# Side work of the attention heads in other slots, and the block exchange split nine to seven

## The chip, the core and the metric

One Trainium2 core runs the whole kernel as one program. Its engines have queues of their own and meet through semaphores: TensorE (PE) multiplies matrices, VectorE (DVE) and ScalarE (ACT) work on elements, GpSimd (POOL) here only issues DMAs, and the first queue (SyncE, SP) issues DMAs and nothing else. ScalarE too has a DMA queue. The metric is the device time of one execution in microseconds (us).

## The reference

Two layers over 512 latent tokens with 2048 channels and 256 context tokens, all in float32, cut to what matters here:

```python
def windowed_attention(q, k, v, k_ctx, v_ctx, sink):      # 12 query heads, 4 key heads, blocks of 128 queries
    def attend_block(args):
        s_win = einsum('bqkgd,bjkd->bkgqj', qn, kw) * scale   # the block and its two neighbours, masked
        s_ctx = einsum('bqkgd,bjkd->bkgqj', qn, k_ctx) * scale
        p = softmax(concatenate([sink_logits, s_ctx, s_win], axis=-1))
        return p_ctx @ v_ctx + p_win @ vw

def attn_fourier_layer(x, ctx, ...):
    h = rmsnorm(x, norm_g) * (1.0 + scale) + shift        # and hc from ctx
    q, k, v, f, z = split(h @ w_in, SPLIT0)
    q, k = apply_rope(q, cos, sin), apply_rope(k, cos, sin)
    y = concatenate([windowed_attention(...), fourier_mix(f, w_f)], axis=-1)
    return x + gate * ((y * silu(z)) @ w_out)

def pool_layer(x, ...):
    h = rmsnorm(x, norm_g) * (1.0 + scale) + shift
    u, z = split(h @ w_in)
    return x + gate * ((multiscale_pool(u, w_grp, layer_scale) * silu(z)) @ w_out)

# output: rmsnorm(pool_layer(attn_fourier_layer(x, ...)))
```

## The kernel before

Activations lie transposed, channels on partitions: `main` holds 16 tiles of 128 channels by 512 tokens. To keep float32 accuracy at the speed of a shorter format, every operand of a large product is split into a rounded part (`_hi`, made by ScalarE) and the rest (`_lo`, made by VectorE), and each product is three matmuls. The weights stream in as units of 256 rows by 512 columns (512 KB each) through four raw slots; ScalarE makes `w_hi` of a unit (L554), VectorE `w_lo` (L985), and TensorE spends 24 matmuls on it. Eight units are a group of 512 output channels. The groups come in the order keys, values, Fourier channels, three of queries, four of gates z (G_Z), four of the output projection (G_O), and then the second layer.

The attention runs beside the four groups of z, one key head (with its three query heads) beside each group. A head is written out by hand as 16 slots, k = 0 to 15, on each engine; tables say in which slot a piece of work stands in each engine's program. The engines run their programs strictly in that order. In a head there are 12 steps, 3 for each of the 4 blocks of 128 queries:

- TensorE makes a step's scores; VectorE takes the masked maximum (`maximum`, L1278), ScalarE the exponential (`exponent`, L755), and VectorE transposes blocks of 32 by 32 of it into `cond_row` (`turn_blocks`, L1288; "turned").
- When the three steps of a block are turned (slots 2, 5, 8 and 11), the block is exchanged: 16 DMAs move 32 partitions each from `cond_row` to `modchunk`, so that keys lie on the partitions. `POOL_MOVES` go through GpSimd's queue (L528) and the others, `SP_MOVES`, through the first queue (L444). After its moves the first queue stores the inverse row sums to DRAM (L449) and, a slot or two later, fetches them back onto all partitions (L456).
- ScalarE makes `pt_hi` of the landed block (slots 4, 7, 10, 13; L765), VectorE `pt_lo` one slot later (L1301), TensorE multiplies with the values (`attend`, slots 6, 9, 12, 15), and VectorE scales the product by the inverse sums into `main` (`block_out`, L1310).
- `pt_hi` and the first turn of the next block wait until all 16 moves have landed. A block's moves wait until the block before has its `pt_lo`, and it has to be turned.
- `q_hi` and `q_lo` (L670, L1251) of the next block's queries are made in slots 2, 5 and 8.

Between these the filler of TensorE is the z group's units, 32 bank steps of six matmuls of 128 by 512, dealt out by `BANK_STEPS`. Side work of VectorE and ScalarE in the heads: in heads 0 and 1 the rotation of two late query tiles each (`last_swap` on ScalarE, L659, begins in slots 1 and 7; `rotate_part` on VectorE has three steps, L1074, L1076 and L1078); in head 3 the splits of `main` tiles 0 to 7 for the output projection, in pairs (`split`, L576 and L1064), and the reload of x, whose tiles are then added to the projection's results: `reload_x` (L741) loads a quarter, 1 MB, through ScalarE's DMA queue over the four tiles just split. The last quarters follow in the first group of G_O. Of that group the fourth bank of the first unit waits for the last `block_out`.

Of the kernel before, what the change touches and what calls it, by code (L numbers as in the profile page):

```python
# [131 lines left out]
SLOTS = 16  # L132
UNIT_SLOTS = (2, 4, 6, 8, 10, 12, 13)
QUERY_SLOTS = (2, 5, 8)
PAIR_SLOTS = (4, 7, 10, 13)
BANK_STEPS = (2,) * 11 + (3, 3, 2, 2, 0)
assert sum(BANK_STEPS) == GROUP * HALVES and len(BANK_STEPS) == SLOTS

# [1 line left out]
HIGH_SLOTS = (4, 7, 10, 13)  # L140
LOW_SLOTS = (5, 8, 11, 14)
ROW_SLOTS = (4, 7, 10, 13)
POOL_MOVES = [(a, (a + x) % 4) for a in range(4) for x in range(2)]
SP_MOVES = [(a, j) for j in range(4) for a in range(4) if (a, j) not in POOL_MOVES]
NEXT_KEYS, NEXT_SCORES = 12, 14
SWAP_SLOTS = (1, 7)
# [48 lines left out]
def build(nc, mod0, weights, modb, cond_in, xT, ctxT, vectors, wf, final_in, ident_in, masks_in, rope_in, dft_tok_in,  # L195
          dft_ch_in, edges_in, outT, inverse_scratch, row_scratch):
    with ExitStack() as whole:
# [128 lines left out]
        def block_source(n, a, j):  # L326

            return block_runs(n, cond_row)[a * QUADRANT:(a + 1) * QUADRANT, j]

        def block_target(n, a, j):  # L330

            return block_runs(n, chunk_flat)[j * QUADRANT:(j + 1) * QUADRANT, a]

        def moves_landed(eng, b):

            eng.wait_ge(pt_landed, 16 * len(SP_MOVES) * (b + 1))
            eng.wait_ge(pt_landed_pool, 16 * len(POOL_MOVES) * (b + 1))

# [152 lines left out]
        def _(pool):  # L491
# [31 lines left out]
            for b in range(KV_HEADS * BLOCKS):  # L523
                pool.wait_ge(turned, (b + 1) * GQA)
                if b:
                    pool.wait_ge(pt_ready, b * GQA)
                for a, j in POOL_MOVES:
                    pool.dma_start(block_target(b % BLOCKS, a, j), block_source(b % BLOCKS, a, j)).then_inc(pt_landed_pool, 16)  # L528
# [9 lines left out]
        def _(act):  # L538
# [130 lines left out]
            def piece(dst, src):  # L669
                nc.scalar.activation(dst, src, ACT.Identity).then_inc(piece_hi, 1)  # L670
# [80 lines left out]
            def exponent(i, k):  # L751

                width, b = score_width(k), i * BLOCKS + k // GQA
                act.wait_ge(negmax_ready, i * STEPS + (k + 1))
                nc.scalar.activation(probs[k % 2][:, 0:width], probs[k % 2][:, 0:width], ACT.Exp,  # L755
                                     bias=stat[:, 1, k % 2:k % 2 + 1], scale=-1.0,
                                     accum_out=rowsum[:, b % 2, k % GQA:k % GQA + 1]).then_inc(exp_done, 1)
# [19 lines left out]
            def attention(i):  # L777

                first, last = i == 0, i == KV_HEADS - 1
                for k in range(SLOTS):  # L780
                    if k == 1:
                        if not first:
                            act.wait_ge(pv_done, i * BLOCKS)
                        piece(v_hi[:, 0:BLOCKS], values[:, :, i * P:(i + 1) * P])
                        piece(v_hi[:, BLOCKS:], values_c[:, :, i * P:(i + 1) * P])
                    if k in QUERY_SLOTS:
                        n = QUERY_SLOTS.index(k) + 1
                        if n >= 2:
                            act.wait_ge(scores_done, i * STEPS + GQA * (n - 1))
                        piece(q_hi[:, n % 2], main[:, i * GQA + FG:(i + 1) * GQA + FG, n * P:(n + 1) * P])  # L790
                    if k < STEPS and (k or first):
                        exponent(i, k)
                    if k < STEPS - 1 and k % GQA != 1:
                        place_sink(i, k + 1)
                    if k in UNIT_SLOTS:
                        hi(i + G_Z, UNIT_SLOTS.index(k) + 2)
                    if k in HIGH_SLOTS:
                        turned_hi(i, HIGH_SLOTS.index(k))
                    if k < STEPS - 1 and k % GQA == 1:
                        place_sink(i, k + 1)  # L800
                    if i < 2:
                        last_swap(i, k)
                    if last and k in PAIR_SLOTS:
                        for t in (2 * PAIR_SLOTS.index(k), 2 * PAIR_SLOTS.index(k) + 1):
                            split(H_MIX0 + t, main[:, t], h_hi[:, t])
                    if last and k == 9:
                        reload_x(0)
                    if k == NEXT_KEYS and not last:
                        act.wait_ge(scores_done, (i + 1) * STEPS)
                        if i:  # L810
                            act.wait_ge(roped, 3 * GROUP + 2 * i)
                        keys_and_first_queries(i + 1)
                        place_sink(i + 1, 0)
                    if k == NEXT_SCORES and not last:
                        act.wait_ge(turned, (i + 1) * STEPS)
                        tanh_bank(i + B_Z, i * GROUP + T_MIX0, 0)
                        exponent(i + 1, 0)
                if last:
                    reload_x(1)
                    act.wait_ge(bank_done, (B_Z + GROUP) * GROUP)  # L820
                    hi(i + G_Z, HALVES + 1)
                    act.wait_ge(turned, (i + 1) * STEPS)
                    for m in range(GROUP):
                        tanh_bank(i + B_Z, i * GROUP + T_MIX0, m)
                else:
                    for m in range(1, GROUP):
                        tanh_bank(i + B_Z, i * GROUP + T_MIX0, m)
                    hi(i + G_Z, HALVES + 1)
# [5 lines left out]
            for i in range(KV_HEADS):  # L834
                attention(i)
# [139 lines left out]
        def _(dve):  # L975
# [338 lines left out]
            def attention(i):  # L1314

                first, last = i == 0, i == KV_HEADS - 1
                for k in range(SLOTS):
                    if k < STEPS and (k or first):
                        maximum(i, k)
                    if k in QUERY_SLOTS:  # L1320
                        n = QUERY_SLOTS.index(k) + 1
                        piece(i * PIECES + (5 + n), q_lo[:, n % 2],
                              main[:, i * GQA + FG:(i + 1) * GQA + FG, n * P:(n + 1) * P], q_hi[:, n % 2])
                    if k == NEXT_SCORES and not last:
                        maximum(i + 1, 0)
                    if k in LOW_SLOTS:
                        turned_lo(i, LOW_SLOTS.index(k))
                    if k == 1:
                        piece(i * PIECES + 4, v_lo[:, 0:BLOCKS], values[:, :, i * P:(i + 1) * P], v_hi[:, 0:BLOCKS])
                        piece(i * PIECES + 5, v_lo[:, BLOCKS:], values_c[:, :, i * P:(i + 1) * P], v_hi[:, BLOCKS:])  # L1330
                    if k < STEPS and k % GQA == GQA - 1:
                        turn_blocks(i, k)
                    if k < STEPS and k % GQA == GQA - 1:
                        invert_sums(i, k // GQA)
                    if k in UNIT_SLOTS:
                        lo(i + G_Z, UNIT_SLOTS.index(k) + 2)
                    if k < STEPS and k % GQA == 1:
                        if k > 1 or first:
                            turn_blocks(i, k - 1)
                        turn_blocks(i, k)  # L1340
                    if k in BLOCK_SLOTS:
                        block_out(i, BLOCK_SLOTS.index(k))
                    if last and k in PAIR_SLOTS:
                        for t in (2 * PAIR_SLOTS.index(k), 2 * PAIR_SLOTS.index(k) + 1):
                            split(H_MIX0 + t, main[:, t], h_hi[:, t], h_lo[:, t])
                    if i < 2:
                        for x, slot in enumerate(SWAP_SLOTS):
                            tile = 3 * GROUP + 2 * i + x
                            for turn in {slot + 2: (0,), slot + 3: (1, 2)}.get(k, ()):
                                rotate_part(tile, main[:, tile], scratch[:], turn)  # L1350
                    if k == NEXT_KEYS and not last:
                        keys_and_first_queries(i + 1)
                    if k == NEXT_SCORES and not last:
                        dve.wait_ge(y_done, i * BLOCKS + (BLOCKS - 1))
                        gate_tile(i, 0)
                        turn_blocks(i + 1, 0)
                        gate_tile(i, 1)
                dve.wait_ge(y_done, (i + 1) * BLOCKS)
                if last:
                    lo(i + G_Z, HALVES + 1)  # L1360
                    for m in range(GROUP):
                        gate_tile(i, m)
                else:
                    gate_tile(i, 2)
                    gate_tile(i, 3)
                    lo(i + G_Z, HALVES + 1)
# [725 lines left out]
```

## Time and profile before

| | us |
|---|---|
| median of 3 runs | 1423.58 |
| lowest and highest of them | 1418.85, 1424.37 |
| the profiled execution's own time | 1417.44 |
| its span, first to last instruction | 1415.6 |
| TensorE busy | 1373.7 |
| VectorE busy | 858.5 |
| ScalarE busy | 513.7 |
| mean granted TensorE clock | 0.996 |

The profiled execution is a run of its own, shorter than all three timed ones; durations below come from it. The second part of the page shows the span in 40 slices of 35.4 us, the busy share in tenths:

```profile
PE   5999999999999999998999999999999999999998
DVE  6545646556777676766646685677666334474434
ACT  5323422244555544444222342112363223333332
DMA  9996567556645556356766656256523233365323
```

The heads fill slices 11 to 19 (384 to 660 us). PE is L1595 throughout, the line of the helper that issues every matmul, so its groups are told apart by their tiles. A busy TensorE row counts overlapping matmuls, whose ends are modelled; its waits stand in brackets in the rows in order of time. The chain of work that ended last passes through the exchanges from 540 us on and is TensorE alone afterwards.

### The profile page before, as it was taken

The page shows a single profiled execution, that of the slowest core. Times are in us where ns is not written, and L with a number is a line of the kernel's source. Part 1 is how long each engine was busy: PE and PEld are TensorE (multiplying, and loading weights), DVE is VectorE, ACT ScalarE, POOL GpSimd, SP SyncE. Part 2 cuts the span into 40 slices and gives each one's busy share as a digit, 9 for nine tenths or more (in the row PEclk, how much of TensorE's full clock was granted, in tenths as well). Part 3 has the DMA queues.
Part 4 walks back from the last instruction along what each step waited for, and adds up shares of the span by engine and source line. Part 5 has one row for each costly group of instructions (what it writes and reads, how often), then busy time and mean ns, then how long its engine had stood idle before and what let it go on. Part 6 is the DMA issues. An engine that isn't in the chain of part 4 may idle for free.

```text
span 1415.6 us, 19050 instructions
## 1 busy us (share of the span) xinstructions
PE 1373.7 (97%) x7258; PEld 1146.2 (81%) x7258; DVE 858.5 (61%) x1295; ACT 513.7 (36%) x766; POOL 137.6 (10%) x273
## 2 busy tenths in 40 slices
PE   5999999999999999998999999999999999999998
PEld 3788888888888888776888888888888888887888
DVE  6545646556777676766646685677666334474434
ACT  5323422244555544444222342112363223333332
POOL 0001111011021322221100101000000000010000
PEclk9999999999999999999999999999999999999999
DMA  9996567556645556356766656256523233365323
GB/s 385 407 393 240 182 209 254 189 187 207 191 112 131 135 124 148 101 157 184 275 190 190 195 183 213 91 166 192 178 90 104 91 103 91 106 202 182 113 90 120
DMA packets 79170, 251.20 MB, mean 177 GB/s; under 512 B 13792, under 2 KB 20976, under 8 KB 77680
## 3 DMA queue, kind: packets, MB, share of 16 engines
q1 hardware_dynamic: 53376, 164.48, 36.4%
q0 software_dynamic: 24032, 80.47, 18.1%
q10 hardware_dynamic: 1680, 5.10, 1.0%
q8 instruction: 57, 0.93, 0.3%
q14 instruction: 25, 0.20, 0.0%
HBM read 231.63 MB, written 4.23 MB: 167 GB/s over the span
## 4 chain that ended last, share of the span: by engine, by line
PE 53%; DVE 3%; ACT 1%; DMA 1%; SPq 1%; issue 1%; POOL 0%; ACTq 0%; DVEq 0%
PE ps L1595 53%; DMA modchunk<-cond_row 1%; SPq L444 1%; DVE pt_lo L1301 1%; ACT pt_hi L765 1%; DVE cond_row L1288 0%; DVE w_lo L985 0%; DVE h_lo L1064 0%; POOL modchunk L528 0%; PE ps L1943 0%; ACT w_hi L554 0%; ACT main L929 0%; DVE tmp L1111 0%; DVE tmp L1278 0%; DVE modchunk L991 0%
## 5 line engine op out<-in xcount | busy, mean ns | idle before, releaser
L1595 PE MATMUL ps<-h_hi,w_hi 128*128 128x512 f32 x1592 | 621.3, 390 | 2.0 <-DVE h_lo L1066 1.0
L1595 PE MATMUL ps<-h_hi,w_lo 128*128 128x512 f32 x1592 | 618.4, 388 | 0.0
L1595 PE MATMUL ps<-h_lo,w_hi 128*128 128x512 f32 x1592 | 618.2, 388 | 0.0
L985 DVE TENSOR_TENSOR w_lo<-raw,w_hi 128x1024 fp32r<-128x1024 f32 x206 | 251.9, 1223 | 397.7 <-ACT w_hi L554 397.2
L554 ACT CAST w_hi<-raw 128x1024 fp32r<-128x1024 f32 x206 | 215.8, 1048 | 618.1 <-PE ps L1595 618.0
L1595 PEld LDWEIGHTS ps<-h_hi,w_hi 128*128 128x128 f32 x1592 | 299.1, 188 | 65.3 <-issue 5.3
L1595 PEld LDWEIGHTS ps<-h_hi,w_lo 128*128 128x128 f32 x1592 | 298.9, 188 | 62.4
L1595 PEld LDWEIGHTS ps<-h_lo,w_hi 128*128 128x128 f32 x1592 | 299.0, 188 | 58.4
L991 DVE CUSTOM_DVE_ANT_0 modchunk<-modchunk,cond_row 128x1024 f32<-128x1024 f32 x128 | 154.5, 1220 | 18.6 <-DMA modchunk<-in_modb 18.3
L493 POOL DMA_DIRECT2D modchunk<-in_modb x128 | 67.7, 529 | 829.0 <-DVE modacc L991 801.0
L528 POOL DMA_DIRECT2D modchunk<-cond_row x128 | 62.6, 497 | 209.6 <-DVE cond_row L1288 205.8
L755 ACT ACTIVATE tmp<-tmp,stat 128x513 f32<-128x513 f32 (+1 forms) x24 | 18.7, 780 | 49.9 <-DVE stat L1278 49.9
L1595 PE MATMUL ps<-k_hi,q_hi 128*128 128x256 f32 (+1 forms) x96 | 29.7, 309 | 7.3 <-DVE q_lo L1251 7.2
L1595 PE MATMUL ps<-pt_hi,v_hi 128*128 128x384 f32 x72 | 26.6, 370 | 10.0 <-DVE pt_lo L1301 10.0
L1595 PE MATMUL ps<-raw,kvmem 128*32 128x128 f32 x512 | 18.8, 293 | 16.1 <-DMA raw<-in_mod 16.0
L755 ACT ACTIVATE kvmem<-kvmem,stat 128x513 f32<-128x513 f32 (+1 forms) x24 | 18.7, 778 | 40.0 <-DVE stat L1278 40.0
L1301 DVE TENSOR_TENSOR pt_lo<-modchunk,pt_hi 128x1536 fp32r<-128x1536 f32 (+1 forms) x16 | 31.2, 1953 | 0.0
L1595 PEld LDWEIGHTS ps<-raw,kvmem 128*32 128x32 f32 x512 | 14.0, 116 | 20.0 <-issue 16.1
L765 ACT CAST pt_hi<-modchunk 128x1536 fp32r<-128x1536 f32 (+1 forms) x16 | 26.2, 1635 | 9.9 <-DMA modchunk<-cond_row 9.9
L1595 PE MATMUL ps<-k_hi,q_lo 128*128 128x256 f32 (+1 forms) x96 | 28.7, 299 | 0.0
L1595 PEld LDWEIGHTS ps<-k_hi,q_hi 128*128 128x128 f32 x96 | 18.1, 188 | 12.8 <-DVE q_lo L1251 10.1
L1595 PE MATMUL ps<-k_lo,q_hi 128*128 128x256 f32 (+1 forms) x96 | 28.4, 296 | 0.0
(230 smaller groups left out, 1369.5 us busy)
## 6 DMA issues: line engine op xcount, KB each, us to landing
raw<-in_weights SPq DMA_DIRECT2D x208, 512.0 KB, 3.6
modchunk<-in_modb POOLq DMA_DIRECT2D x128, 512.0 KB, 4.6
raw<-in_mod SPq DMA_DIRECT2D x32, 512.0 KB, 9.4
modchunk<-in_mod SPq DMA_DIRECT2D x16, 512.0 KB, 7.4
cond_row<-in_mod SPq DMA_DIRECT2D x16, 512.0 KB, 9.0
main<-in_xT SPq DMA_DIRECT2D x4, 1024.0 KB, 8.4
main<-in_xT ACTq DMA_DIRECT2D x4, 1024.0 KB, 7.1
out<-pooled SPq DMA_DIRECT2D x16, 256.0 KB, 2.1
```

The costliest lines, as they stand in the source:

```text
L444: sp.dma_start(block_target(n, a, j), block_source(n, a, j)).then_inc(pt_landed, 16)
L493: pool.dma_start(modchunk[:, slot], src).then_inc(chunk_landed[slot], 16)
L528: pool.dma_start(block_target(b % BLOCKS, a, j), block_source(b % BLOCKS, a, j)).then_inc(pt_landed_pool, 16)
L554: nc.scalar.copy(last_hi[j - HALVES] if last else w_hi[:, j % 2], src).then_inc(hi_ready, 1)
L755: nc.scalar.activation(probs[k % 2][:, 0:width], probs[k % 2][:, 0:width], ACT.Exp, bias=stat[:, 1, k % 2:k % 2 + 1], scale=-1.0, accum_ou ...
L765: nc.scalar.copy(whole_turned(n, pt_hi), whole_landed(n)).then_inc(pt_hi_ready, GQA)
L985: nc.vector.tensor_tensor(low, src, high.bitcast(F32), ALU.subtract).then_inc(lo_ready, 1)
L991: nc.vector.tensor_tensor_reduce(out=modchunk[:, half], in0=modchunk[:, half], in1=cond_row[:, half * (D // 2):(half + 1) * (D // 2)], sca ...
L1301: nc.vector.tensor_tensor(whole_turned(n, pt_lo), whole_landed(n), whole_turned(n, pt_hi).bitcast(F32), ALU.subtract).then_inc(pt_ready, GQA)
L1595: return nc.tensor.matmul(out, lhsT, rhs, start=start, stop=stop, skip_group_check=True)
```

## The change

Four things change. The pairs of splits in the last head move one slot earlier (3, 6, 9, 12 instead of 4, 7, 10, 13), on ScalarE and VectorE. The reload of x's first quarter moves from slot 9 to slot 13 of that head, behind `pt_hi` of the last block. The second and third step of each rotation in heads 0 and 1 move into the slot of the first. Of the 16 moves of an exchange GpSimd issues seven instead of eight, in another order, and the first queue nine.

```diff
-PAIR_SLOTS = (4, 7, 10, 13)
+PAIR_SLOTS = (3, 6, 9, 12)
...
-POOL_MOVES = [(a, (a + x) % 4) for a in range(4) for x in range(2)]
+POOL_MOVES = [(a, (a + x) % 4) for x in range(2) for a in range(4) if a + 4 * x < 7]
...
-                    if last and k == 9:
+                    if last and k == HIGH_SLOTS[-1]:
                         reload_x(0)
...
                             tile = 3 * GROUP + 2 * i + x
-                            for turn in {slot + 2: (0,), slot + 3: (1, 2)}.get(k, ()):
+                            for turn in {slot + 2: (0, 1, 2)}.get(k, ()):
                                 rotate_part(tile, main[:, tile], scratch[:], turn)
```

VectorE in slots 3 to 5 of head 0 (L1074, L1076 and L1078 are the rotation, L1278 the maximum, L1288 the turns):

```order
 L1074 TENSOR_TENSOR scratch<-scratch,rope 128x512
-L1278 ISA kvmem,stat<-ps,masks,kvmem 128x640
-L1278 ISA stat 128x1
-L985 TENSOR_TENSOR w_lo<-raw,w_hi 128x1024
-L1288 STREAM_TRANSPOSE cond_row<-tmp 128x20x32
-L1288 STREAM_TRANSPOSE cond_row<-kvmem 128x20x32
 L1076 TENSOR_TENSOR main<-main,rope 128x512
 L1078 TENSOR_TENSOR main<-main,scratch 128x512
+L1278 ISA kvmem,stat<-ps,masks,kvmem 128x640
+L1278 ISA stat 128x1
+L985 TENSOR_TENSOR w_lo<-raw,w_hi 128x1024
+L1288 STREAM_TRANSPOSE cond_row<-tmp 128x20x32
+L1288 STREAM_TRANSPOSE cond_row<-kvmem 128x20x32
 L1278 ISA tmp,stat<-ps,masks,tmp 128x640
```

The rotation's last two steps stand ahead of the maximum of step 4, the weight unit and the two turns, and no longer behind them. The same happens at slot 10 and in head 1.

VectorE in slots 3 to 5 of head 3, where L1064 is the pair of `h_lo`:

```order
-L1278 ISA kvmem,stat<-ps,masks,kvmem 128x640
-L1278 ISA stat 128x1
-L985 TENSOR_TENSOR w_lo<-raw,w_hi 128x1024
-L1288 STREAM_TRANSPOSE cond_row<-tmp 128x20x32
-L1288 STREAM_TRANSPOSE cond_row<-kvmem 128x20x32
 L1064 TENSOR_TENSOR h_lo<-main,h_hi 128x512 x2
+L1278 ISA kvmem,stat<-ps,masks,kvmem 128x640
+L1278 ISA stat 128x1
+L985 TENSOR_TENSOR w_lo<-raw,w_hi 128x1024
+L1288 STREAM_TRANSPOSE cond_row<-tmp 128x20x32
+L1288 STREAM_TRANSPOSE cond_row<-kvmem 128x20x32
```

The pair stands ahead of the same five instructions. ScalarE at the end of head 3, before (L741 is the reload of x, L576 the pair of `h_hi`, L765 `pt_hi`):

```order
284 L755 ACTIVATE tmp,rowsum<-tmp,stat 128x513
285 L748 COPY kvmem<-vec 128x1
286 L741 DMA main<-in_xT 128x2048
287 L755 ACTIVATE kvmem,rowsum<-kvmem,stat 128x513
288 L554 CAST w_hi<-raw 128x1024
289 L765 CAST pt_hi<-modchunk 128x1920
...
294 L765 CAST pt_hi<-modchunk 128x1536
295 L576 CAST h_hi<-main 128x512 x2
296 L741 DMA main<-in_xT 128x2048
```

and now:

```order
284 L755 ACTIVATE tmp,rowsum<-tmp,stat 128x513
285 L748 COPY kvmem<-vec 128x1
286 L576 CAST h_hi<-main 128x512 x2
287 L755 ACTIVATE kvmem,rowsum<-kvmem,stat 128x513
288 L554 CAST w_hi<-raw 128x1024
289 L765 CAST pt_hi<-modchunk 128x1920
...
293 L576 CAST h_hi<-main 128x512 x2
294 L554 CAST w_hi<-raw 128x1024
295 L765 CAST pt_hi<-modchunk 128x1536
296 L741 DMA main<-in_xT 128x2048 x2
```

Both quarters of x now stand one behind the other after the last `pt_hi`, and the two pairs of splits a slot ahead of theirs. TensorE's order is the same.

## Rows read from the trace of the kernel before

**Rows 1.** The page, part 1: busy us of each engine.
```profile
PE 1373.7 (97%) x7258; PEld 1146.2 (81%) x7258; DVE 858.5 (61%) x1295; ACT 513.7 (36%) x766; POOL 137.6 (10%) x273
```

**Rows 2.** Stretches: busy us (instructions) per engine, clock, DMA share, GB/s.
```profile
595.00:670.00 75.00, 66.42 (x312) 56.70 (x311) 48.10 (x71) 34.68 (x62) 17.28 (x35) 0.95 0.60 170
...
800.00:1000.00 200.00, 200.00 (x884) 165.64 (x883) 141.94 (x207) 54.23 (x62) 15.34 (x29) 1.00 0.55 173
```

**Rows 3.** TensorE in time: start, us, operation, [idle before <- releaser].
```profile
406.21 0.45 PE L1595 MATMUL ps<-k_hi,q_hi 128*128 128x384 f32 x1 [1.97 <-DVE q_lo L1251]
...
435.92 0.44 PE L1595 MATMUL ps<-pt_hi,v_hi 128*128 128x384 f32 x1 [0.41 <-DVE pt_lo L1301]
...
538.00 0.44 PE L1595 MATMUL ps<-k_hi,q_hi 128*128 128x384 f32 x1 [0.64 <-DVE q_lo L1251]
...
570.41 0.69 PE L1595 MATMUL ps<-pt_hi,v_hi 128*128 128x384 f32 x1 [3.30 <-DVE pt_lo L1301]
...
608.64 0.45 PE L1595 MATMUL ps<-k_hi,q_hi 128*128 128x384 f32 x1 [2.02 <-DVE q_lo L1251]
...
622.63 0.39 PE L1595 MATMUL ps<-k_hi,q_hi 128*128 128x256 f32 x1 [0.65 <-DVE q_lo L1251]
...
643.88 0.69 PE L1595 MATMUL ps<-pt_hi,v_hi 128*128 128x384 f32 x1 [5.26 <-DVE pt_lo L1301]
...
657.68 0.45 PE L1595 MATMUL ps<-pt_hi,v_hi 128*128 128x384 f32 x1 [0.65 <-DVE pt_lo L1301]
```

**Rows 4.** VectorE in time, heads 0 and 3.
```profile
398.05 0.88 DVE L1278 CUSTOM_DVE_ANT_0 kvmem<-ps,masks,kvmem 128x640 f32<-128x640 f32 x1 [1.98 <-PE ps L1595]
...
403.50 0.65 DVE L1076 TENSOR_TENSOR main<-main,rope 128x512 f32<-128x512 f32 x1
...
404.19 0.69 DVE L1078 TENSOR_TENSOR main<-main,scratch 128x512 f32<-128x512 f32 x1
...
418.86 0.56 DVE L1251 TENSOR_TENSOR q_lo<-main,q_hi 128x384 fp32r<-128x384 f32 x1 [0.81 <-ACT q_hi L670]
...
606.02 1.30 DVE L1064 TENSOR_TENSOR h_lo<-main,h_hi 128x512 fp32r<-128x512 f32 x2
...
637.37 0.71 DVE L1288 STREAM_TRANSPOSE cond_row<-tmp 128x512 f32<-128x512 f32 x1 [3.66 <-DMA modchunk<-cond_row]
...
660.10 0.67 DVE L1310 TENSOR_TENSOR main<-ps,kvmem 128x384 f32<-128x384 f32 x1 [2.47 <-PE ps L1595]
...
669.65 1.22 DVE L985 TENSOR_TENSOR w_lo<-raw,w_hi 128x1024 fp32r<-128x1024 f32 x1
```

**Rows 5.** ScalarE's loads of x (ACTq) in time, head 3.
```profile
627.29 0.35 ACTq L741 DMA_DIRECT2D main<-in_xT  x1
...
655.99 0.33 ACTq L741 DMA_DIRECT2D main<-in_xT  x1
```

**Rows 6.** Waits, 370 to 670: us in total, times, longest.
```profile
ACT pt_hi L765 <- DMA modchunk<-cond_row: 9.9, 4, 4.9
```

**Rows 7.** Issues: KB, us to landing; of 615, 629.7, all, 653.9 us.
```profile
modchunk<-cond_row SPq DMA_DIRECT2D x2, 60.0 KB, 2.2
...
modchunk<-cond_row SPq DMA_DIRECT2D x2, 60.0 KB, 6.5
...
kvmem<-inverses SPq DMA_DIRECT2D x16, 192.0 KB, 4.5
...
kvmem<-inverses SPq DMA_DIRECT2D x1, 192.0 KB, 5.5
```

**Rows 8.** Stretch after TensorE's longest wait, as rows 2.
```profile
643.88:648.60 4.72, 4.72 (x15) 4.72 (x16) 1.74 (x3) 0.00 (x0) 3.86 (x8) 0.51 0.42 109
```

**Rows 9.** First queue (SPq) in time, last exchange of head 3.
```profile
644.47 4.96 SPq L444 DMA_DIRECT2D modchunk<-cond_row  x8
...
653.95 0.32 SPq L456 DMA_DIRECT2D kvmem<-inverses  x1
```

**Rows 10.** GpSimd in time, third exchange of head 2.
```profile
559.12 1.47 POOL L528 DMA_DIRECT2D modchunk<-cond_row  x3 [3.13 <-issue]
```

## The prediction

> **What bounds the kernel now.** I read the page's first part, then the stretches with the granted clock, then TensorE's waits in order of time, and last the queues. TensorE is busy 97% of the span [rows 1]. From 800 to 1000 us it has no idle time, 884 matmuls in 200 us, so 0.226 us each; from 595 to 670 it is busy 66.4 of 75 us at a clock of 0.95 [rows 2]. So only waits of TensorE can be won, and those that this change can touch lie in the four heads (384 to 660 us). In them each block of 128 queries goes round one loop: VectorE turns the probabilities, sixteen small transfers exchange them between partitions, ScalarE rounds them (pt_hi), VectorE takes the rest (pt_lo) and turns the next block. TensorE fills the time with weight units and waits only where the loop comes later than its fillers last. The waits [rows 3]: 1.97 us in head 0 for q_lo of slot 5, 0.41 for pt_lo of slot 11 (head 1 repeats both); in head 2 only 0.64 in the same slot 5, and 3.30 at 570.41; in head 3 2.02, 0.65, 5.26 and 0.65. That is 17.3 us in all with head 1.
>
> **The rotations (heads 0 and 1).** The second and third step of a rotation, 0.65 and 0.69 us on VectorE, 1.33 together, stand between the turns of slot 4 and the maximum of slot 5 [rows 4], hence ahead of q_lo, for which TensorE waits 1.97. They go into slot 3, where VectorE sits idle for 1.98 us before the maximum of slot 4 [rows 4]: hidden. Head 2 is the same slot without a rotation, and waits 0.64 [rows 3]. So 1.33 a head, 2.7 in all. The second rotation moves likewise from slot 10 to 9; the gap there I put at 1 us, so the next maximum is late by 0.3 and pt_lo still comes 1 us earlier: the 0.41 goes twice, 0.8. If the cover of slot 3 were gone, each would cost its 1.3 again.
>
> **The splits (head 3).** A pair of h_lo costs VectorE 1.30 [rows 4] and ScalarE about as much ahead of it. Moved before the turns of the slots they no longer delay q_lo. But unlike the rotation they need ScalarE's exponent and casts first, so they end about 0.5 after the maximum of slot 4 could start; of the 2.02 wait only 1.3 - 0.5 = 0.8 goes. In slot 6 the same pair pushes the maximum and exponent of slot 7 by about 1.1, which leaves 0.6 of the 0.65 of slot 8. In slot 12 it has room, since VectorE waits for TensorE there, and pt_lo of the last block comes earlier by more than its 0.65. Sum 0.8 + 0.6 + 0.65 = 2.05.
>
> **x's first quarter.** The 5.26 us wait is the load of 1 MB that ScalarE issues at 627.29 [rows 5], in the middle of the third exchange: ScalarE waits 4.9 for it, the longest of the four times that pt_hi waits for a landing at all [rows 6], and the exchange's last transfers took 6.5 us to land instead of 2.2 [rows 7]. Moved behind pt_hi of slot 13 it meets no exchange. VectorE was ready to turn at 633.7 and waited 3.66 for the landing [rows 4]; without the 4.3 us it need not wait, even with the exchange 0.6 longer. Without the splits behind the turns (1.3, and about 1 of waiting for ScalarE's half of them) pt_lo then ends some 6.0 earlier than before, and TensorE waited 5.26: the wait goes whole, 5.3. With it goes a loss of clock: TensorE did nothing for 5.26 us and then ran at 0.51, half of 2.4 GHz: 15 matmuls in 4.72 us [rows 8], 0.315 each; the last block's twelve at full clock take 2.2, 0.185 each. 15 x 0.13 = 2.0. Together 7.3.
>
> What is late next? Call T the start of attention on block 2 of the last head (643.88 before). Attention on block 3 then starts at T + 11.1 (657.68 less 0.65 wait less 2.0 clock, from 643.88) and ends at T + 13.3. VectorE's next product (block_out, 660.10) needs the inverse sums, fetched by the first queue 9.48 us after its first move [rows 9]; with one move more and T + 0.4 for that first move, at T + 10.5. A fetch lands in 4.5 us by the median, so at T + 15.0, already 1.7 late: before, the stall had covered it. And now two quarters of x, 2 MB, are issued just ahead of it, at about T + 9. The exchange behind one quarter landed 4.3 later [rows 7]; by that row the fetch lands at T + 19.3, 6.0 late. The fetch of 653.95, with a quarter issued 2 us behind it, took 5.5 [rows 5, 7]: 2.7 late. From block_out to the weight unit that TensorE needs third, VectorE works without a pause from 660.10 to 670.87 [rows 4], and TensorE's two units before it last 48 x 0.226 = 10.9: no slack, so a late block_out comes back one for one. Bounds 1.7 and 6.0; I take the mean of 2.7 and 6.0, 4.4.
>
> By the Trainium skill, DMA: Bandwidth & Descriptors, Queues, rings and completion order, a DMA engine takes turns between the queues that have work, a packet at a time. By that the 192 KB fetch would share with x's queue rather than stand behind it, and be late by little more than its 1.7. The trace speaks against equal turns: the exchange's transfers issued behind x's took 6.5 us for 60 KB. With it the sum below would be about 2.7 lower (a rival).
>
> **Nine to seven.** The first queue needs 0.62 us a move (4.96 for 8) [rows 9], GpSimd 0.49 (1.47 for 3) [rows 10]. So GpSimd's eighth begins 3.4 after its first and the first queue's 4.3: the first queue's is the last to land already. With nine it lands 0.62 later, in all 16 exchanges; GpSimd's end is earlier by 0.49 and waited for by nobody. Where does it show? In the first and last exchange of a head ScalarE or a maximum that waits for TensorE comes later anyway (0 to 0.3, hidden). In the second, in heads 0 and 1, turning and pt_hi start at the landing, and q_lo of slot 8 waits for ScalarE's q_hi [rows 4] behind them: TensorE's loads already hang on it there, so +0.6 twice, 1.2. Head 2, with no side work in that slot, shows no wait there, and head 3 has just won 0.6. The bounds are 0 and 16 x 0.62 = 9.9; 1.2 is what the rows place by place give. Behind the nine moves in the same queue stand the store of the inverse sums, a weight load and the fetch; only the last fetch is waited for, and it is counted.
>
> **Sum.** -2.7 -0.8 -2.05 -7.3 +4.4 +1.2 = -7.2 us. The profiled execution took 1417.44 (span 1415.6), which gives 1410.2. It lies 6.1 under the median of the runs, 1423.58, and the forecast is for such a median: 1416.4, with 1413 to 1420 as this case's own range. What a measurement can tell from no change is about 0.5%, 7.1 us, so the forecast lies on that line.
>
> **Rivals.**
> 1. The fetch isn't held up by x (chance 0.20): its term is 1.7, the sum -9.9, 1413.7. For it: 5.5 us in the one fetch that met a quarter of x. Against it: the exchange's 6.5.
> 2. GpSimd's stop goes too (0.13). At 556 us GpSimd stood still for 3.13 us between its fifth and sixth move [rows 10], which gave the 3.30 wait and 3.5 us at half clock, worth 1.3. With seven moves it may fall elsewhere. 4.6 more, -11.8, 1411.8. Against it: no row says what stopped it, so it may as well stop there again.
> 3. The first queue's ninth move is felt in more places, or the splits gain nothing because ScalarE is late with them (0.15): -7.2 + 3.1 (five more exchanges) + 2.05 = -2, 1421.5.
> 4. Slower (0.07): the first queue becomes the bound of the loop. It decides where pt_hi waits for the landing in every exchange: 9.9 instead of 1.2, and where the waits of 2 us grow past 3.3, after which the rows show half clock, three of them cost 2.0 more each. -7.2 + 8.7 + 6.0 = +7.5, 1431. Against it: before only 4 of 16 pt_hi wait for a landing at all [rows 6].
> 5. The change does next to nothing (0.03): TensorE's waits were those of this one execution, and x's quarter collides as much in its new place.
>
> **Numbers.** Forecast 0.42, rivals 0.20, 0.13, 0.15, 0.07, 0.03. Faster by over 0.5%: half the forecast's 0.42 (0.21), 0.17 of the first and 0.12 of the second, 0.50. Slower 0.07. The rest 0.43. The range takes in the second rival with the first's gain on top (1409) and the third with the longest fetch and 2.0 of half clock behind it (1425): 1408 to 1426.
>
> **What would show it.** In the profile after: q_lo's wait in slot 5 of heads 0 and 1 near 0.64; a wait of about 0.6 in slot 8 of both that was not there; no wait before block 2 of head 3 and clock 1.00 in that stretch; the exchange of 625 landing in 2.3; the fetch of the last inverse sums taking 7 to 9 us and a new wait of TensorE, 3 to 6 us in one or two pieces, at the start of the output projection. A gain above 12 us, or no wait at that start, would make the step on the fetch wrong; a wait of 2 us or more in slot 8 would make nine to seven dearer than I say. Outside 384 to 675 us nothing should change.

## The result, and the profile after

The changed kernel takes 1408.63 us (median of 6 runs, 1405.91 to 1412.57). The kernel before took 1423.97 beside it (6 runs, 1418.85 to 1424.84). The ratio of their runs is 0.9907, 95% interval 0.9888 to 0.9927: 13.2 us faster (10.4 to 15.9; the medians differ by 15.3), where 7.2 was forecast. The direction is right, the size is nearly double, and 1408.63 lies at the low edge of the range. The profiled execution took 1406.85 us (span 1405.2), 10.6 less than the one before. One run of the kernel before, beside e1 to e4, took 5602.72 us and is left out of their ratios.

The page's first part, answering to [rows 1], and the two stretches with clock, answering to [rows 2]:

```profile
PE 1370.2 (98%) x7258; PEld 1142.9 (81%) x7258; DVE 858.2 (61%) x1295; ACT 514.1 (37%) x766; POOL 129.7 (9%) x257
```

```profile
595.00:670.00 75.00, 67.88 (x322) 56.93 (x322) 50.94 (x72) 34.23 (x57) 12.71 (x26) 1.00 0.69 199
800.00:1000.00 200.00, 200.00 (x884) 165.59 (x883) 142.66 (x210) 51.74 (x58) 15.84 (x30) 1.00 0.55 172
```

The second stretch has 884 matmuls in 200 us, as before. The first issues 322 instead of 312, at clock 1.00 instead of 0.95. TensorE's waits in time, from 384 to 675 us, answering to [rows 3]:

```profile
404.79 0.45 PE L1595 MATMUL ps<-k_hi,q_hi 128*128 128x384 f32 x1 [0.64 <-DVE q_lo L1251]
...
484.33 0.39 PE L1595 MATMUL ps<-k_hi,q_hi 128*128 128x256 f32 x1 [1.07 <-DVE q_lo L1251]
...
601.56 0.45 PE L1595 MATMUL ps<-k_hi,q_hi 128*128 128x384 f32 x1 [1.78 <-DVE q_lo L1251]
...
642.62 0.44 PE L1595 MATMUL ps<-pt_hi,v_hi 128*128 128x384 f32 x1 [0.84 <-DVE pt_lo L1301]
650.50 0.50 PE L1595 MATMUL ps<-h_hi,w_hi 128*128 128x512 f32 x1 [1.42 <-DVE main L1310]
660.69 0.47 PE L1595 MATMUL ps<-h_hi,w_hi 128*128 128x512 f32 x1 [3.03 <-DVE w_lo L985]
```

Slot 5 of heads 0 and 1 waits 0.64 instead of 1.97. Slot 8 of these heads has new waits (0.55, not shown, and 1.07). The 3.30 of head 2 and the 5.26 of head 3, before its block 2, are gone. The row at 642.62 is the start of block 3 of head 3: it waits 0.84 where 0.65 stood. 1.78 stands in head 3 instead of 2.02, and two new waits, 1.42 and 3.03, stand at the start of the output projection. With 0.64 in head 2 and 0.26 more the waits come to 10.9 us; before they were 17.3.

VectorE's maximum of slot 4 in head 0, ahead of which it now idles 0.67 instead of 1.98 us; the two releasers of the new waits at the output projection, also on VectorE; and the last exchange behind which they stand (first queue, ScalarE's loads), answering to [rows 4, 5, 9]:

```profile
397.96 0.88 DVE L1278 CUSTOM_DVE_ANT_0 kvmem<-ps,masks,kvmem 128x640 f32<-128x640 f32 x1 [0.67 <-PE ps L1595]
...
649.79 0.66 DVE L1310 TENSOR_TENSOR main<-ps,kvmem 128x384 f32<-128x384 f32 x1 [7.22 <-DMA kvmem<-inverses]
...
659.33 1.22 DVE L985 TENSOR_TENSOR w_lo<-raw,w_hi 128x1024 fp32r<-128x1024 f32 x1
```

```profile
630.64 5.59 SPq L444 DMA_DIRECT2D modchunk<-cond_row  x9
...
640.25 0.32 SPq L456 DMA_DIRECT2D kvmem<-inverses  x1
```

```profile
639.25 0.82 ACTq L741 DMA_DIRECT2D main<-in_xT  x2
```

Both quarters of x leave at 639.25, one microsecond ahead of the fetch of the last inverse sums. VectorE stands 7.22 us for that fetch. The landings (KB each, us to landing) of the loads issued from 638 to 642 us, and of the last exchange's moves, answering to [rows 7]:

```profile
main<-in_xT ACTq DMA_DIRECT2D x2, 1024.0 KB, 9.2
...
kvmem<-inverses SPq DMA_DIRECT2D x1, 192.0 KB, 9.4
...
modchunk<-cond_row SPq DMA_DIRECT2D x9, 48.0 KB, 3.7
```

And GpSimd in the first exchange of head 3, which answers to [rows 10]:

```profile
589.17 0.50 POOL L528 DMA_DIRECT2D modchunk<-cond_row  x1 [20.93 <-DVE cond_row L1288]
592.35 2.93 POOL L528 DMA_DIRECT2D modchunk<-cond_row  x6 [2.69 <-issue]
```

The stop that stood between the fifth and the sixth move of head 2's third exchange is now behind the first move of head 3's first.

### The profile page after: what moved, and what is told of

Same layout as the page of the kernel before. It is cut to its first block, busy times and chain, and to the rows that moved or that the text cites. A ratio compares the mean times of both kernels' runs of the same rounds, so it can differ in the third digit from the quotient of the medians.

```text
span 1405.2 us, 19050 instructions
## 1 busy us (share of the span) xinstructions
PE 1370.2 (98%) x7258; PEld 1142.9 (81%) x7258; DVE 858.2 (61%) x1295; ACT 514.1 (37%) x766; POOL 129.7 (9%) x257
## 4 chain that ended last, share of the span: by engine, by line
PE 51%; DVE 3%; DMA 2%; SPq 1%; ACT 1%; issue 1%; POOL 0%; ACTq 0%; DVEq 0%
PE ps L1595 51%; SPq L444 1%; DMA modchunk<-cond_row 1%; DMA kvmem<-inverses 1%; DVE pt_lo L1301 1%; DVE w_lo L985 1%; ACT pt_hi L765 0%; DVE cond_row L1288 0%; DVE tmp L1111 0%; DMA inverses<-inverse 0%; DVE main L1115 0%; PE ps L1943 0%; ACT w_hi L554 0%; POOL modchunk L528 0%; ACT main L929 0%
## 5 line engine op out<-in xcount | busy, mean ns | idle before, releaser
L528 POOL DMA_DIRECT2D modchunk<-cond_row x112 | 54.8, 497 | 203.3 <-DVE cond_row L1288 200.1
L1595 PE MATMUL ps<-raw,kvmem 128*32 128x128 f32 x512 | 18.8, 293 | 15.9 <-DMA raw<-in_mod 15.7
L765 ACT CAST pt_hi<-modchunk 128x1536 fp32r<-128x1536 f32 (+1 forms) x16 | 26.2, 1638 | 8.5 <-DMA modchunk<-cond_row 7.3
```

The source lines that it names most:

```text
L765: nc.scalar.copy(whole_turned(n, pt_hi), whole_landed(n)).then_inc(pt_hi_ready, GQA)
L1595: return nc.tensor.matmul(out, lhsT, rhs, start=start, stop=stop, skip_group_check=True)
```

## The experiments

The four parts were run one at a time, then the stop, then what the runs pointed to. A ratio is always to the runs of the kernel before in the same session (medians 1421.81, 1421.64 and 1421.08 in the three), and "less" is read from it unless medians are named; for few runs it can differ from the quotient of the medians by a microsecond or two.

**e1_reload: x's quarter alone.**

```diff
-                    if last and k == 9:
+                    if last and k == HIGH_SLOTS[-1]:
```

> Only x's first quarter moves to slot 13; all else as before. Theory of the forecast: the collision goes, but the splits still stand behind the turns, so of the 5.26 us wait before block 2 of head 3 about 1.5 stays (3.7 go), no half clock follows (2.0), and the last fetch of the inverse sums is late by 2 to 3: net -3, with a new wait of TensorE at the start of the output projection of about 2.5. Rival: the quarter of x collides as much in its new place, net 0 or slower.

1419.17 us, ratio 0.9976 (0.9964 to 0.9988), 3.4 us less. TensorE before block 2 of head 3, and at the start of the output projection:

```profile
642.59 0.45 PE L1595 MATMUL ps<-pt_hi,v_hi 128*128 128x384 f32 x1 [0.59 <-DVE pt_lo L1301]
...
671.46 0.47 PE L1595 MATMUL ps<-h_hi,w_hi 128*128 128x512 f32 x1 [3.03 <-DVE w_lo L985]
```

The collision's wait before block 2 goes from 5.26 to 0.59, where 1.5 was expected to stay. The late fetch comes in its place: VectorE stands 5.95 us for it, TensorE then 3.03 with half clock behind. (A wait of 1.01, 0.65 before, stands ahead of block 3; its releaser is `pt_lo` and not the fetch.) The 2.9 that the prediction gave to this part and its late fetch lies within the interval.

**e2_moves: nine to seven alone.**

```diff
-POOL_MOVES = [(a, (a + x) % 4) for a in range(4) for x in range(2)]
+POOL_MOVES = [(a, (a + x) % 4) for x in range(2) for a in range(4) if a + 4 * x < 7]
```

> Only the exchange is dealt nine to seven. Theory: the landing of each exchange is 0.6 later, which TensorE feels in slot 8 of heads 0 and 1 (0.55 to 1.07 each in the profile of the change) and little elsewhere, but GpSimd's stop of 3.13 us, which came after its 152nd DMA of the program in both profiles, moves from the third exchange of head 2 to the first of head 3 and takes the 3.30 us wait and 1.3 of half clock with it: net -2.5. Rival: the stop is a chance event that the split doesn't touch, then net +1.2 or more.

1419.14 us, ratio 0.9985 (0.9974 to 0.9996), 2.1 us less, where the prediction had 1.2 more. GpSimd in the first exchange of head 3:

```profile
596.97 0.50 POOL L528 DMA_DIRECT2D modchunk<-cond_row  x1 [21.10 <-DVE cond_row L1288]
600.16 2.93 POOL L528 DMA_DIRECT2D modchunk<-cond_row  x6 [2.69 <-issue]
```

The third exchange of head 2 has no stop and TensorE no wait of 3.30 there. In head 3, slot 5 waits 3.44 instead of 2.02, with half clock behind it. So the stop now costs head 3 1.4 us more of waiting and the half clock, where it cost head 2 3.30 us and half clock.

**e3_pairs: the splits alone.**

```diff
-PAIR_SLOTS = (4, 7, 10, 13)
+PAIR_SLOTS = (3, 6, 9, 12)
```

> Only the pairs of splits move. Theory: waits of head 3 of 2.02 and 0.65 shrink by 0.8 and 0.6, the collision's wait of 5.26 by about 2.3, the last of 0.65 goes: net -4.3. Rival: ScalarE is late with the pairs and nothing but 0.65 is won.

1418.79 us, ratio 0.9973 (0.9961 to 0.9984), 3.8 us less. Slot 5 of head 3 waits 1.03 instead of 2.02 and slot 8 no longer, as the prediction has it (0.8 and 0.6). But the wait before block 2 also falls, from 5.26 to 3.57:

```profile
610.83 0.44 PE L1595 MATMUL ps<-k_hi,q_hi 128*128 128x384 f32 x1 [1.03 <-DVE q_lo L1251]
...
643.77 0.44 PE L1595 MATMUL ps<-pt_hi,v_hi 128*128 128x384 f32 x1 [3.57 <-DVE pt_lo L1301]
```

Alone, the splits take a part of a wait that x's move takes whole. The four gains can't simply be added. At the start of the output projection a new wait stands, 1.96 us for `w_lo` with half clock behind it, since VectorE waits 5.13 us for the last fetch here too.

**e4_rotations: the rotations alone.**

```diff
-for turn in {slot + 2: (0,), slot + 3: (1, 2)}.get(k, ()):
+for turn in {slot + 2: (0, 1, 2)}.get(k, ()):
```

> Only the rotation's last steps move. Theory: the 1.97 us waits of slot 5 in heads 0 and 1 fall to 0.64 and the 0.41 of slot 11 go: net -3.5. Rival: the later maximum of slot 4 gives it back, net 0.

1416.31 us (4 runs), ratio 0.9951 (0.9933 to 0.9969), 7.0 us less (the medians differ by 5.5), where the sum has 3.5. The wait of slot 5 is what was forecast:

```profile
406.36 0.44 PE L1595 MATMUL ps<-k_hi,q_hi 128*128 128x384 f32 x1 [0.64 <-DVE q_lo L1251]
```

Not all of the 3.5 shows in this profile: in slot 8 of head 1 a wait of 0.96 stands that before did not have. What else, then, did the wait of 1.97 cost? The profile of before showed nothing behind it, but its time of 1417.44 lies under every timed run of that kernel. So it was profiled again.

**e8_before_again: the kernel before, unchanged.**

> The kernel before, unchanged, for a second profile of it. Theory C (the median of before lies 6 us above its first profile because the waits of 1.97 us in heads 0 and 1 are followed by half clock in most executions and were not in the profiled one): a profile near the median of 1422 shows one or more stretches of 3.41 us at half clock just behind 1.97 waits, as those of two single parts did. Theory D (the difference lies outside the heads): no half clock before 560 us in it, and a span that is longer elsewhere. Ratio 1.000.

1422.3 us, ratio 1.0006 (0.9994 to 1.0018). The profiled execution has a span of 1418.6, 3.0 longer. Its slot 5 of head 0, then the 4 us that follow it, and the same 4 us in the first profile of before (stretch, then busy us and instructions of TensorE, its loads, VectorE, ScalarE and GpSimd, then the clock):

```profile
406.11 0.61 PE L1595 MATMUL ps<-k_hi,q_hi 128*128 128x384 f32 x1 [1.97 <-DVE q_lo L1251]
```

```profile
406.11:410.11 4.00, 4.00 (x13) 3.53 (x14) 3.21 (x5) 1.27 (x5) 1.34 (x3) 0.57 0.44 159
```

```profile
406.21:410.21 4.00, 4.00 (x22) 3.74 (x23) 3.21 (x5) 1.27 (x5) 1.34 (x3) 1.00 0.32 110
```

The same wait of 1.97, and behind it 13 matmuls at a clock of 0.57 in one execution, 22 at 1.00 in the other. Nine matmuls fewer at 4.00/22 = 0.182 each are 1.6 us, and head 1 shows the same: 3.2 for both, the 3.0 of the span. Over the six profiles that have rotations in the old place (before, e1, e2, e3, e5, e8) there are twelve such waits, and seven have half clock behind them. No wait of 0.64 in these slots has it. So the forecast's term for the rotations is about right for the profiled execution, and short by up to 3.2 for the median; at seven of twelve it is 1.9 (an estimate). 3.5 and 1.9 are 5.4, inside e4's interval (4.4 to 9.5).

**e5_stop_between and e6_after_stop_between: is the stop a count of GpSimd's DMAs?** In e5, on the kernel before (in e6, on the changed kernel, with two pieces instead of six):

```diff
-pool.dma_start(masks[:].rearrange("p a n -> p (a n)"), masks_in).then_inc(attn_landed, 16)
+for j in range(6):
+    part = slice(j, j + 1 if j < 5 else MASK_TILES)
+    pool.dma_start(masks[:, part].rearrange("p a n -> p (a n)"),
+                   masks_in[:, part.start * P:part.stop * P]).then_inc(attn_landed, 16)
```

> The kernel before, with the load of the causal masks cut in six pieces: GpSimd issues five more DMAs in all, the same bytes, and nothing of the change is in it. Theory A (GpSimd's stop of 3.13 us comes after a fixed number of its DMAs, 152 of the program in every trace so far): it now falls after 80 moves instead of 85, between two exchanges of head 2, where nobody waits; the wait of 3.30 us at 570 us and the half clock behind it (3.41 us at half, so 1.7) are gone: 5.0 us less, ratio about 0.9965. Theory B (the stop belongs to the place in the program, the third exchange of head 2, whatever was issued before): the wait stays, ratio 1.000.

> The changed kernel with the masks' load cut in two pieces: one more DMA of GpSimd. Theory A (count of DMAs): the stop falls between the last exchange of head 2 and the first of head 3, and the wait of 1.78 us at 601.6 falls to the 1.2 or less that the rotations leave there: 0 to 1.2 us less than the changed kernel, a time near 0.9905 of the kernel before. Theory B (stop bound to its place): the wait of 1.78 stays.

e5: 1421.21 us, ratio 1.0004 (0.9994 to 1.0014). e6: 1411.38, ratio 0.9932 (0.9915 to 0.9948). The theory of a count of all its DMAs fell: with five more of them the stop stands where it stood.

```profile
562.02 1.47 POOL L531 DMA_DIRECT2D modchunk<-cond_row  x3 [3.17 <-issue]
```

e6 is then in effect the changed kernel again. In terms of moves alone, though, the old place (10 exchanges of eight and 5 more) and the new one (12 of seven and 1 more) are both behind GpSimd's 85th move.

**e7_eight_eight: the changed kernel with eight to eight** (and six pieces of the masks, as in e5).

> The changed kernel with the moves dealt out eight to eight again and the masks' load cut in six, so that GpSimd's stop again falls between two exchanges; against the changed kernel with the stop between two exchanges it differs in the nine to seven alone. If nine to seven itself costs what the waits before block 8 of heads 0 and 1 show (0.55 and 1.07 in the changed kernel), those go and this one is 1.0 to 1.6 us faster. If these waits come from the rotations and not from the ninth move (one of 0.96 stood there with the rotations alone), they stay and the two are equal within 0.5 us.

1411.88 us (4 runs), ratio 0.9931 (0.9915 to 0.9948), the same as e6. The premise that the stop falls between exchanges failed: it stands behind the 85th move again, in head 2, where TensorE now waits 4.13 us.

```profile
555.76 1.47 POOL L531 DMA_DIRECT2D modchunk<-cond_row  x3 [3.18 <-issue]
```

Slot 8 shows no wait in head 0 and 0.65 in head 1, against 0.53 and 1.22 in e6: the ninth move costs 0.5 and 0.6 there, near the 0.6 each of the prediction. The 0.65 that is left in head 1 is not the ninth move's: e4 has 0.96 there with eight to eight. Against this cost, nine to seven takes the stop out of head 2. Between the two deals the times can't tell a difference; the profiles differ by 3.3 us of span in favour of nine to seven, which one execution each doesn't prove.

**e9 to e12: the fetch and the stop, with the changed kernel beside them.** e9 is the changed kernel. e10 reloads the first two quarters of x behind the last block:

```diff
-                    if last and k == HIGH_SLOTS[-1]:
-                        reload_x(0)
...
-                    reload_x(1)
...
             hi(G_O, 2)
+            reload_x(0)
+            reload_x(1)
```

e11 gives GpSimd an eighth move in the very first exchange only:

```diff
+SWAPPED = (3, 0)
...
-                for a, j in POOL_MOVES:
+                for a, j in POOL_MOVES + [SWAPPED] * (b == 0):
```

e12 has both.

> The changed kernel, unchanged, as the measure for the three beside it and for a second profile. Ratio to the kernel before 0.991 as the first time. GpSimd's stop after its 85th move again, in the first exchange of head 3, and the wait of 1.42 to 2.9 and the wait for w_lo of 1.5 to 3.0 at the start of the output projection again, with the last fetch of an inverse block in flight for 9.5 us.

> The changed kernel with the first two quarters of x reloaded behind the exponents and casts of head 3, at the start of the output projection, so that none of them is in flight beside the last exchange or the last fetch. Theory A (the fetch is late because x's two loads share the DMA engines with it): the fetch lands in about 4.5 us instead of 9.5, TensorE's waits of 1.42 and 3.03 fall to 0.5 or less in all: 4 us less than the changed kernel, ratio about 0.988. Theory B (the output projection's start waits anyway for VectorE's 16 sums and w_lo, whatever the fetch does): 1 us less or nothing. What it could cost: if x is then late for the residual additions, a new wait there.

> The changed kernel with one move of the very first exchange given to GpSimd (eight to eight there, nine to seven in the 15 others). Theory A' (GpSimd's stop of about 3 us comes behind its 85th move, as in all ten profiles so far, whatever else it issued before): the 85th is now the last move of head 2's last exchange, the stop falls between two exchanges, and the first exchange of head 3 is issued without it (seven moves on end, x7); TensorE's wait of 1.78 at 601.6 falls to 1.2 or less and none of half clock can follow it: 0.6 to 2 us less than the changed kernel. Theory B' (the stop is bound to something else that fell on the 85th move by chance): it stays in an exchange.

> The two edits before together, the version that the runs so far point to: the gains add, 4.6 to 6 us less than the changed kernel, ratio to the kernel before about 0.987. If the two quarters' reload costs anything later, less.

| run | us, median | ratio to before | interval |
|---|---|---|---|
| e9 changed kernel | 1410.68 | 0.9929 | 0.9916 to 0.9942 |
| e10 x late | 1405.08 | 0.9886 | 0.9871 to 0.9900 |
| e11 uneven deal | 1409.89 | 0.9918 | 0.9905 to 0.9930 |
| e12 both | 1404.24 | 0.9890 | 0.9873 to 0.9907 |

The fetch, issued beside x's two quarters in e9 and without them in e10 (landings), and VectorE's product behind it in e9 and e10:

```profile
main<-in_xT ACTq DMA_DIRECT2D x2, 1024.0 KB, 10.9
...
kvmem<-inverses SPq DMA_DIRECT2D x1, 192.0 KB, 10.7
```

```profile
kvmem<-inverses SPq DMA_DIRECT2D x1, 192.0 KB, 4.8
```

```profile
653.46 0.66 DVE L1310 TENSOR_TENSOR main<-ps,kvmem 128x384 f32<-128x384 f32 x1 [10.28 <-DMA kvmem<-inverses]
```

```profile
650.20 0.67 DVE L1309 TENSOR_TENSOR main<-ps,kvmem 128x384 f32<-128x384 f32 x1 [4.01 <-PE ps L1594]
```

Without x beside it the fetch lands in 4.8 instead of 10.7, VectorE waits for TensorE and no longer for the fetch, and TensorE's waits at the start of the output projection (4.05 and 1.49 in e9) are gone: the medians differ by 5.6, where 4 was expected. The late x shows in no new wait: from 670 us on TensorE waits 0.9 and 0.2 us in e10, as it does in the changed kernel.

But e10's profile has a wait of another kind, ahead of block 3, where e9 has none, and half clock behind it. ScalarE's `pt_hi` stands 3.10 us there for the last exchange, with no x in flight (VectorE's `pt_lo` follows, then TensorE):

```profile
642.85 1.48 ACT L765 CAST pt_hi<-modchunk 128x1536 fp32r<-128x1536 f32 x1 [3.10 <-DMA modchunk<-cond_row]
...
646.24 0.45 PE L1594 MATMUL ps<-pt_hi,v_hi 128*128 128x384 f32 x1 [2.19 <-DVE pt_lo L1300]
```

So block 3 came late, which gave the fetch time. e12 doesn't have this, and it also settles another rival, GpSimd's load of 1 MB (`cond_row<-row`), which is in flight beside the fetch in the changed kernel too (issued at 642.86, the fetch at 640.25). In e12 the fetch leaves at the same 640.25 and that load even sooner, and the fetch lands in 5.5:

```profile
641.89 0.57 POOL L532 DMA_DIRECT2D cond_row<-row  x1 [7.95 <-DVE pt_lo L1302]
...
kvmem<-inverses SPq DMA_DIRECT2D x1, 192.0 KB, 5.5
```

VectorE still waits for it (4.26), and TensorE 1.85 us for `w_lo` behind that: about the 1.7 that the prediction gave to a fetch that no x holds up.

In the Trainium skill (DMA: Bandwidth & Descriptors, Queues, rings and completion order) a DMA engine takes turns between its queues, a packet at a time. What the trace shows is that 192 KB on the first queue needed as long as 2 MB issued just ahead on ScalarE's, so the rule gave this fetch no protection. How the engines shared out their packets was not read from any row.

The first queue and GpSimd in e11, first exchange of head 3, and GpSimd in e9:

```profile
589.51 5.59 SPq L446 DMA_DIRECT2D modchunk<-cond_row  x9
```

```profile
591.87 3.43 POOL L530 DMA_DIRECT2D modchunk<-cond_row  x7 [23.15 <-issue]
```

```profile
589.75 0.50 POOL L528 DMA_DIRECT2D modchunk<-cond_row  x1 [20.73 <-DVE cond_row L1288]
592.94 2.94 POOL L528 DMA_DIRECT2D modchunk<-cond_row  x6 [2.69 <-issue]
```

One move more, in the very first exchange, puts the stop between two exchanges, as the theory of a count of moves has it. But it isn't spent while GpSimd stands idle there. Both queues wait for the same turn; the first queue's moves start at 589.51 as in e9 (589.49), GpSimd's at 591.87 instead of 589.75, and released by nothing that the profile shows. The stop is taken when the 86th move is due, after its wait. That is 2.1 us late instead of 2.7, and all seven behind it: GpSimd's last move is issued by 595.3 instead of 595.9, and TensorE's wait in slot 5 of head 3 is 1.06 instead of 2.02. So the half of the expectation that hides the stop failed. (This profiled execution was e11's slowest, with a wait of 2.04 and half clock ahead of block 2 that e9 and e12 don't have.) e11's time (medians 0.8 apart from e9) says nothing: e6 and e9, in effect the changed kernel, gave 1411.38 and 1410.68, and its first measurement 1408.63.

e12 is the version that beats both kernels, with e10, from which it can't be told apart: 1404.24 us, 15.6 less than before by the ratio. e12 takes the uneven deal along, but its gain is the late x. From 384 to 675 us it issues 1393 matmuls where the changed kernel issued 1376 (1363 in e9) and before 1332, at full clock:

```profile
384.00:675.00 291.00, 283.22 (x1393) 241.66 (x1392) 211.09 (x325) 147.18 (x273) 58.69 (x119) 1.00 0.61 153
```

## Why the prediction was right in direction and half the size

Each part alone, beside its term in the sum:

| part | term | alone, us | from its interval |
|---|---|---|---|
| x's quarter with the late fetch | -7.3 + 4.4 = -2.9 | -3.4 | -5.1 to -1.7 |
| rotations | -3.5 | -7.0 | -9.5 to -4.4 |
| splits | -2.05 | -3.8 | -5.5 to -2.3 |
| nine to seven | +1.2 | -2.1 | -3.7 to -0.6 |
| the four added | -7.2 | -16.3 | |
| the four together, measured | | -13.2 | -15.9 to -10.4 |

- **The rotations: a mis-sized term.** The waits did as forecast, 1.97 to 0.64 and 0.41 to nothing, twice. What the sum left out is the half clock that follows such a wait in seven cases of twelve. The profiled execution of before had none, and the prediction carried its sum over to a median 6.1 us higher without asking where those 6.1 stood. Half of them (3.0 of span, e8 against before) stood behind the very waits that the rotations' move shortens.
- **Nine to seven: a term with the wrong sign.** The ninth move costs what was said: 0.5 to 0.6 in slot 8 of heads 0 and 1 (e7 against e6). The failed step is that GpSimd's stop was taken to stay. The prediction had its moving as the second rival (0.13), worth 4.6; alone the part measured 3.3 less than its term. In the changed kernel the stop stands in head 3 and leaves a wait of 1.78; in e9 and e6, the same kernel in effect, it is 2.02 and 2.66, with half clock behind both.
- **The splits: right where they were counted, in the main** (1.03 left of 2.02, slot 8 gone). The wait ahead of block 3 goes in e3, e6 and e9, but 0.84 stands there in the first profile of the changed kernel. Alone they take 1.7 more out of x's wait, which the changed kernel loses anyway; e3's profile gives 3.4 back at the output projection, so its 3.8 isn't accounted for wait by wait.
- **x's quarter: right.** The wait before block 2 is gone (0.59 in e1) with its half clock: the stretch from 595 to 670 has 1.00.
- **The late fetch: right in its mechanism, too small, and its nearly exact size is luck.** A landing after 7 to 9 us was forecast, 9.4 came, and 10.7 in e9. Waits of 3 to 6 us were forecast, 1.42 + 3.03 = 4.45 came, beside 4.4 in the sum. But this execution had no half clock behind them; e9 had, behind its 4.05. What the start of the output projection costs in each profile stands below: 4.7 us in this one, 6.0 to 8.8 in three others, and 1.4 and 1.7 where no x is beside the fetch. The first rival, that x would not hold the fetch up, is wrong, and its 1.7 is what is left when x is out of the way.
- **Rivals 3 and 4** (the first queue as the bound): from 370 to 670 us ScalarE's pt_hi waits for a landing more often than in [rows 6], but not long:

```profile
ACT pt_hi L765 <- DMA modchunk<-cond_row: 7.3, 6, 1.9
```

In e10 one of these waits is 3.1 and TensorE feels it, ahead of block 3. What makes the last exchange land late in one execution and not in another stays open.

TensorE's first wait at the output projection in e9, then the 4 us behind this wait in the first profile of the changed kernel and in e9:

```profile
654.18 0.50 PE L1595 MATMUL ps<-h_hi,w_hi 128*128 128x512 f32 x1 [4.05 <-DVE main L1310]
```

```profile
650.50:654.50 4.00, 4.00 (x17) 3.28 (x18) 3.93 (x6) 0.65 (x2) 1.06 (x2) 1.00 0.74 242
```

```profile
654.18:658.18 4.00, 4.00 (x11) 3.13 (x12) 3.93 (x6) 0.66 (x2) 1.07 (x2) 0.59 0.46 134
```

Six matmuls fewer fit in the 4 us at a clock of 0.59. What this stretch costs in all can be read from one matmul, the first of block 3 of head 3, which starts at 657.68 in the first profile of before. How much earlier it starts, less how much shorter the whole span is, is given back behind it:

| profile | first matmul of block 3 | earlier by | span shorter by | given back |
|---|---|---|---|---|
| changed kernel | 642.62 | 15.1 | 10.4 | 4.7 |
| e6 | 643.48 | 14.2 | 8.2 | 6.0 |
| e9 | 643.75 | 13.9 | 6.7 | 7.2 |
| e11 | 645.39 | 12.3 | 3.5 | 8.8 |
| e10, x late | 646.24 | 11.4 | 10.0 | 1.4 |
| e12, x late | 641.65 | 16.0 | 14.3 | 1.7 |

The forecast's -7.2, with 1.9 to 3.2 of half clock and the 3.3 of the stop, is -12.4 to -13.7; measured is -13.2. That the two corrections add is arithmetic over separate runs, with intervals of 1.5 us or more to either side, not a measurement of its own. It also leaves out the half clock that the changed kernel meets behind its own new waits (e6, e9). And the profiles give less than the runs: the spans differ by 10.4 in the first pair and by 9.7 between e8 and e9. About 3 of the 13.2 us are in no pair of profiles here, and where they stand is open.

What stays open above all is what stops GpSimd. It is no count of all its DMAs (e5), and it stands ahead of its 86th move however they are dealt (e2, e7, e11), but no row names a cause.

## What to carry to other kernels

Before a sum is laid on a median, profile the kernel before a second time: what differs between a fast profile and the median (here half clock behind waits of 2 us) may sit in the places that the change touches. Where a large load is moved out of one short transfer's way, look for the next short transfer in its new place, since it can lose most of the gain again (4.7 to 8.8 against 7.3 here; 5.6 us came back when the load moved on). A stop of an engine that no row explains should be counted against what that engine issues, since a change in the deal can move it.

## What was not expected of the hardware

- GpSimd stands for 2.7 to 3.2 us between its 85th and 86th move in every profile with one deal throughout, seven or eight moves an exchange, and with five other DMAs more ahead of them. Where the 86th is the first of an exchange, idle time ahead of it doesn't hide the stop (2.1 us late in e11). A shorter stop (0.5 us) follows the fourth move.
- A wait of TensorE of 1.97 us is followed by half clock in seven cases of twelve, at the same two places of the program (13 against 22 matmuls in 4 us). Waits up to 1.52 us had none behind them in the heads; one of 2.07 and one of 2.66 had, while 1.78 and 3.03 in the changed kernel's first profile had none. That profile has full clock throughout the heads and the start of the output projection, e9, of the same kernel, two stretches of half clock: both first profiles here were lucky ones.
- A 192 KB fetch with 2 MB issued a microsecond ahead on another queue lands when they do (9.4 and 9.2 us; 10.7 and 10.9), and in 4.8 or 5.5 without them.
